# Two transformer blocks on one core: conditioning chunks regrouped between TensorE and VectorE, key copies first, unread products at the head

**Profiler page.** The page is one execution under the profiler, slowest core; times in us unless marked ns, Lnnn a source line. Parts: engine busy times, 40 slices in busy tenths (PEclk is TensorE's granted clock), DMA queues, the critical chain, the costliest instruction groups (busy, mean ns, idle before and its releaser), DMA issues.

```text
span 1416.4 us, 17548 instructions
## 1 busy us (share of the span) xinstructions
PE 1374.5 (97%) x6930; PEld 718.0 (51%) x6930; DVE 491.9 (35%) x1100; ACT 257.5 (18%) x477; POOL 20.2 (1%) x22
## 2 busy tenths in 40 slices
PE   8999999999999999999999999999989999999999
PEld 4655444444444444334333343334359874888843
DVE  4767112111211211111111111112164664967696
ACT  3552101110110111011110111101133434211100
POOL 0000000000000000000000000000000000003200
PEclk9999999999999999999999999999999999999999
DMA  9979999999999999999999999999999423754400
GB/s 327 409 294 364 422 428 428 427 428 428 428 429 427 429 428 428 429 429 428 429 428 428 429 428 429 429 428 428 419 395 375 173 95 121 236 171 157 155 22 30
DMA packets 80991, 496.38 MB, mean 350 GB/s; under 512 B 6289, under 2 KB 43878, under 8 KB 53330
## 3 DMA queue, kind: packets, MB, share of 16 engines
q1 hardware_dynamic: 80340, 494.70, 85.7%
q10 hardware_dynamic: 606, 1.06, 0.2%
HBM read 494.69 MB, written 1.05 MB: 350 GB/s over the span
## 4 chain that ended last, share of the span: by engine, by line
PE 72%; DMA 22%; DVE 4%; issue 1%; ACT 1%; SPq 0%; DVEq 0%; ACTq 0%
PE PS L1058 20%; PE PS L1084 12%; DMA ring<-in_w_gate_up_dram 11%; DMA qk<-in_w_gate_up_dram 8%; PE PS L1447 7%; PE PS L1043 6%; PE PS L1202 5%; PE PS L1490 5%; PE PS L1093 3%; DMA store<-in_w_gate_up_dram 3%; PE PS L883 2%; PE PS L1329 2%; PE PS L775 1%; PE PS L1070 1%; PE PS L754 1%
## 5 line engine op out<-in xcount | busy, mean ns | idle before, releaser
L1058 PE MATMUL PS<-ring,store 128*64 128x512 f32 x1360 | 300.8, 594 | 13.4 <-DMA ring<-in_w_gate_up_dram 13.0
L2331 DVE TENSOR_SCALAR store<-PS 128x512 f32<-128x512 f32 x32 | 22.1, 691 | 622.0 <-PE PS L1058 622.0
L1058 PEld LDWEIGHTS PS<-ring,store 128*64 128x64 f32 x1360 | 94.1, 137 | 207.3 <-issue 171.2
L1084 PE MATMUL PS<-ring,store 128*64 128x512 f32 x704 | 154.8, 592 | 0.0
L1043 PE MATMUL PS<-store,rows 128*128 128x64 f32 x1024 | 121.3, 272 | 0.2 <-DVE store L2308 0.2
L1043 PEld LDWEIGHTS PS<-store,rows 128*128 128x128 f32 x1024 | 119.7, 192 | 1.1 <-issue 1.1
L1700 ACT ACTIVATE store<-store 128x512 f32<-128x512 f32 x32 | 20.1, 629 | 449.8 <-DVE store L2331 449.8
L1084 PEld LDWEIGHTS PS<-ring,store 128*64 128x64 f32 x704 | 49.3, 137 | 90.7 <-issue 89.1
L1202 PE MATMUL PS<-ring,xc 128*128 128x240 f32 (+1 forms) x448 | 93.3, 366 | 0.1
L1202 PEld LDWEIGHTS PS<-ring,xc 128*128 128x128 f32 x448 | 83.7, 190 | 5.3 <-issue 0.4
L1058 PE MATMUL PS<-qk,store 128*64 128x512 f32 x336 | 75.9, 593 | 6.2 <-DMA qk<-in_w_gate_up_dram 6.2
(11 more groups left out here) (444 smaller groups left out, 1458.4 us busy)
## 6 DMA issues: line engine op xcount, KB each, us to landing
ring<-in_w_gate_up_dram SPq DMA_DIRECT2D x82, 2048.0 KB, 35.0
ring<-in_w_down_dram SPq DMA_DIRECT2D x43, 2048.0 KB, 37.1
qk<-in_w_gate_up_dram SPq DMA_DIRECT2D x20, 2048.0 KB, 37.5
ring<-in_w_gate_up_dram SPq DMA_DIRECT2D x28, 1024.0 KB, 5.6
ring<-in_w_ada_dram SPq DMA_DIRECT2D x24, 1024.0 KB, 14.9
store<-in_w_gate_up_dram SPq DMA_DIRECT2D x11, 2048.0 KB, 34.8
xc<-in_w_down_dram SPq DMA_DIRECT2D x10, 2048.0 KB, 36.4
store<-in_w_down_dram SPq DMA_DIRECT2D x10, 2048.0 KB, 37.7
```

What stands on the lines that cost most here:

```text
L1058: mm = pe.matmul(bank(b)[CAP * h:CAP * (h + 1), :], xg[:, k, :], w[:, b * FE + h * 512:b * FE + (h + 1) * 512], start=False, stop=(k == KD ...
L1084: mm = pe.matmul(bank(3)[CAP * h:CAP * (h + 1), :], lhs, w[:, (f % 2) * D + h * 512:(f % 2) * D + (h + 1) * 512], start=False, stop=(f == 7))
L2331: v.tensor_scalar(g_min, bank(0), LIMIT, None, ALU.min).then_inc(clipped, 1)
```

**Timings so far.**

- executions: 1414.79, 1417.64, 1418.2 us; median 1417.64
- profiled execution: 1418.23 us, its span 1416.4 us
- PE busy: 1374.5 us (97%)
- DVE busy: 491.9 us (35%)
- ACT busy: 257.5 us (18%)
- read from HBM: 494.69 MB, 350 GB/s over the span
- chain that ended last: PE 72%, DMA 22%, DVE 4%

**Reference program.**

```
h    = rmsnorm(x, g_attn_norm);  proj = h @ w_in            # block 1
mix  = [rmsnorm(pool_mixer(u)), rmsnorm(mla_attention(...))]
x    = x + mix @ w_out
x    = x + moe(rmsnorm(x))                                   # 32 experts, top 4
x    = rmsnorm(x, g_final)
...
mod  = c_2 @ w_ada_2 + b_ada_2                               # block 2: 6 x 1024 numbers
shift1, scale1, gate1, shift2, scale2, gate2 = split(mod)
x    = x + gate1 * (mixer(rms(x, g1) * (1 + scale1) + shift1) @ w_out)
x    = x + gate2 * ffn(rms(x, g2) * (1 + scale2) + shift2)
```

**Change tried.** It regroups the conditioning chunks and moves some edges of the order:

- **Groups and places.** Chunks come in the order g 0, 1, 2, 3. PE does 0 to 7 (g 0) and 20 to 23 (g 3): 0 and 1 where they were, 2 and 3 in the routing (6 and 7 stood there), 4 to 7 in the gap. The four products behind the key transposes are gone. VectorE does 8 to 19: the eight of g 1 as before and the four of g 2, each in two passes over 128 x 1024 into `scale_sum`. Four chunks leave SP's order ahead of the experts (`N_MOE` 14 for 18) and two times two stand in `AFTER` ahead of in2 chunks 6 and 7.
- **The gap.** `keep_ada(2)` now stands inside `rsqrt_by_act`, ahead of VectorE's wait for the square root. `turn_mod(0, 0)` follows `ada(4..7)` on PE, `keep_mod` and `norm_gain` for norm 1 stand ahead of `keep_cols`. In expert 0 they are gone.
- **In2.** `turn_mod(2, 2)` is gone; `sum_gate` and `sum_columns` come a chunk earlier; two of VectorE's new chunks follow the gates' steps (`add_ada(18)`, `add_ada(19)`); a second `sum_columns` (eight products) stands behind `turn_bias`.
- **First block.** VectorE copies the keys ahead of `pooled`; PE's `scores` of the first two heads wait for two of the four copies.
- **Head.** Seven products of zeros that nobody reads, once the first of three pieces of a memset is done.

```diff
+WARM = 7
-ADA_CHUNKS = [(g, k) for g in (0, 2, 1, 3) for k in range(0, KD, 1 if g < 2 else 2)]
+ADA_CHUNKS = [(g, k) for g in range(2) for k in range(KD)] + [(g, k) for g in (2, 3) for k in range(0, KD, 2)]
-ADA_SEGMENTS = (0, 6, 8, 12, 20, 24)
+ADA_SEGMENTS = (0, 2, 4, 8, 20, 24)
-N_OUT1 = N_KVB + 1 + 4
+N_OUT1 = N_KVB + 1
...
-         *("in2",) * 9)
+         "in2", "ada", "ada", "in2", "ada", "ada", *("in2",) * 7)
...
-ADA_DVE = range(12, 20)
+ADA_DVE = range(8, 20)
...
+            pe.wait_ge(dve_own, 1)
+            for _ in range(WARM):
+                pe.matmul(bank(0)[:, 0:P], mod[:, 0, 0:P], mod[:, 0, 0:P], start=True, stop=True)
             pe.wait_ge(sig["vec_in"], (len(VEC_FIRST) + 1) * 16)
...
-            for i in range(2, 6):
-                ada(i)
...
+                pe.wait_ge(sig["k_cols"], 2 if g < 2 else 4)
...
-            for i in range(8, 12):
+            for i in range(4, 8):
                 ada(i)
+            turn_mod(0, 0)
             pe.wait_ge(sig["z_ready"], 4)
...
-                if c == 2:
-                    turn_mod(2, 2)
-                if c == 4:
+                if c == 3:
                     sum_gate((6, 7))
...
             turn_bias()
+            pe.wait_ge(sig["ada_kept"], 3 + 12)
+            sum_columns(0, KD, scale_sum).then_inc(sig["mod_turned"], 1)
             in2(8, 0)
...
+            act.wait_ge(sig["mod_cols"], 2)
             keep_cols(lambda k: modg[:, k:k + 1], lambda k: modc[:, k:k + 1], base=4)
...
                 do.tell(mean, "root_in")
+                if meanwhile:
+                    meanwhile()
                 dve.wait_ge(sig["root_out"], do.told["root_in"])
...
-                         both, mean_z, rsqrt_tmp[:, 0:NT], "rows_ready")
+                         both, mean_z, rsqrt_tmp[:, 0:NT], "rows_ready", lambda: keep_ada(2))
             do.tell(v.tensor_scalar(rows[:, 0, :], rows[:, 0, :], both[:, 0:1], None, ALU.mult), "rows_ready")
+            keep_mod(0, 0)
+            norm_gain(0, 8, "norm1_g_2", "mod_cols")
...
+                dst, parts = (gate_shift, 1) if g == 1 else (scale_sum, 2)
+                for p in range(parts):
+                    w, c = slot(n)[:, p * SLOT // parts:(p + 1) * SLOT // parts], c_rep[:, k + p, 0:1]
...
+            add_ada(18)
             dve.wait_ge(sig["ff_ln"], 1)
...
             do.tell(v.tensor_tensor(logf, fg, logf, ALU.subtract), "gates_ready")
+            add_ada(19)
```

More of the change, by code:

```diff
@@ L111 @@
 N_AFTER = N_MOE + EXPERTS * SLOTS
-AFTER = ("ada", "ada", "ada", "ada", "in2", "in2", "ada", "ada", "in2", "ada", "ada", "in2", "ada", "ada", "in2", "ada", "ada",
-         *("in2",) * 9)
+AFTER = ("ada", "ada", "ada", "ada", "in2", "in2", "ada", "ada", "in2", "ada", "ada", "in2", "ada", "ada", "in2", "ada", "ada", "in2", "ada", "ada",
+         "in2", "ada", "ada", *("in2",) * 7)
 HALF_E = SLOTS // 2
@@ L982, in turn_mod @@
             def turn_mod(g, b):
-                pe.wait_ge(sig["ada_kept"], 3 if g else 2)
+                pe.wait_ge(sig["ada_kept"], 3)
                 for q in range(4):
@@ L1028, in _ @@
             add_x(4)
-            ada(6)
+            ada(2)
             pe.wait_ge(sig["routed"], 1)
@@ L2112, in _ @@
             do.tell(v.tensor_copy(k_rows[:, :, :, 0:NOPE], kv_rows[:, :, :, 0:NOPE]), "roped")
+            for b in range(4):
+                dve.wait_ge(sig["qk_turned"], 4 + b + 1)
+                do.tell(v.tensor_copy(qk_1[:, b, :, 1, :],
+                                      bank((0, 1, 4, 5)[b])[0:QK, :].rearrange("p (h t) -> p h t", h=2)), "k_cols")
             dve.wait_ge(sig["mix_done"], 2)
@@ L2371, in _ @@
             do.tell(v.tensor_copy(lists[:, 0:33], list_f[:, 0:33]), "lists_ready")
-            keep_mod(0, 3)
-            norm_gain(0, 8, "norm1_g_2")
             def half_expert(e):
@@ L2451, in add_ada @@
                 n = ADA_AT[i]
[L2452 removed]
+                g, k = ADA_CHUNKS[i]
                 dve.wait_ge(landed[slot_of(n)], 16 * LANDINGS[n])
[L2454 to L2464 removed]
+                dst, parts = (gate_shift, 1) if g == 1 else (scale_sum, 2)
+                for p in range(parts):
+                    w, c = slot(n)[:, p * SLOT // parts:(p + 1) * SLOT // parts], c_rep[:, k + p, 0:1]
+                    if k + p == 0:
+                        ins_ = v.tensor_scalar(dst, w, c, None, ALU.mult)
+                    else:
+                        ins_ = v.scalar_tensor_tensor(out=dst, in0=w, scalar=c, in1=dst, op0=ALU.mult, op1=ALU.add)
+                    if p < parts - 1:
+                        do.step(ins_)
+                do.tell(ins_, "ada_kept")
+                if (g, k) == (1, 0):
+                    do.step(v.tensor_tensor(dst[0:1, 0:D], dst[0:1, 0:D], gate_bias, ALU.add))
+            for i in range(8, 18):
                 add_ada(i)
[L2466 to L2468 removed]
             do.step(v.memset(conv_x[:, :, 0:3], 0.0))
@@ L2528, in _ @@
             do.tell(v.tensor_copy(bias_r[0:48, P:P + T], bank(7)[0:48, 0:T]), "bias_kept")
-            dve.wait_ge(sig["mod_turned"], 3)
+            dve.wait_ge(sig["mod_turned"], 2)
             a = VEC_ROWS["b_ada_2"][0]
-            do.tell(v.tensor_tensor(modc[:, 24:32], bank(0)[:, 0:8], vcol[:, a:a + 8], ALU.add), "mod_cols")
+            do.tell(v.tensor_tensor(modc[:, 24:40], bank(0)[:, 0:16], vcol[:, a:a + 16], ALU.add), "mod_cols")
+            norm_gain(1, 32, "norm2_g_2")
             heads = list(attention_heads(2))
```

68 lines of the change are left out of this document (25 added, 43 removed).

**Effect.** Change in run time: +0.47%.

The changed kernel takes 1424.19 us (median of 5, 1422.38 to 1428.04) against 1417.64 (1414.63 to 1420.08): ratio 1.0047, 95% interval 1.0035 to 1.0059, so slower by 6.5 us where 3.3 were worked out. Its profiled execution took 1423.76 us with a span of 1422.0, 5.6 us more than before. The forecast of 1421 was on the right side and the time lies in its range, but above the forecast's own case: it is beyond 1421.9, where the prediction lets "slower" begin.

What follows compares the result with a forecast made beforehand. Expert weight DMA, its start held by slots and PE's first-block progress, then PE behind the experts, were taken as bounds. Terms -0.4 + 2.5 + 1.25 = +3.3 us on 1418.2 gave 1421.5, median forecast 1421; range 1415 to 1424.5.

Steps and rivals of the forecast that it cites:

- the forecast's own case: Whole kernel: the forecast as worked out, 1421 us, 1419.5 to 1422.5 by its bounds; chance 0.57.
- line at 1421.9: Total time from which the result counts as slower (chance 0.33) and no longer as same (0.57).
- three signs of being wrong: Expert stream starting or ending over 1 us off; in2 row at half speed; PE waiting ahead of first scores.
- Rival 1: Gap, possibly head: idle pieces of PE lower the clock again, costing 2.5 us more, 1423.5 us; chance 0.12.
- Rival 2: In2: w_out_2 lands 1 to 3 us later than reckoned, PE waits at first scores; 1422 to 1424; chance 0.10.
- What bounds the kernel: Expert weight DMA, its start held by slots and PE's first-block progress; behind the experts, PE to the end.
- Rival 4: Experts: with 4 MB less in front the stream starts and ends 9.8 us earlier; 1411.5 us; chance 0.08.
- Head: Kernel start: seven unread products gain 0, as PE waits for w_in's DMA anyway; bounds 0 to -0.3 us.
- First block: Up to the output projection: without ada(2..5) PE gains little, VectorE setting the pace; -0.4 us, bounds +0.6 and -3.6.
- Gap: Behind the experts: transposes wait for VectorE's norm, which now waits for ada; +2.5 us, bounds +2.2 to +2.9.
- In2: In2 on PE: turn_mod(2, 2) goes, -0.60, a second sum_columns comes, +1.84; +1.25 us.
- Queue: DMA ahead of w_out_2: 4 MB more, landing 1104.2 to 1105.4, margin 0.4 to 1.6 us; cost 0.

Runs made afterwards that it cites:

- a_fill1: The changed kernel with 18 unread products in PE's idle time ahead of the first block's output projection; 1424.06 us, ratio 1.0043.
- a_three: The changed kernel with the edits of a_fill1, a_swap and a_gap together, without the products at the head; 1419.37 us, ratio 1.0006.
- a_all: a_three with 18 unread products behind the last scatter, ahead of PE's branch; 1420.72 us, ratio 1.0018.
- kernels b_: Follow-up kernels made from the kernel before the change, not from the changed one; medians from 1414.73 to 1420.68 us.
- a_gap: The changed kernel with keep_ada(2) moved behind the scaling of row tile 0 and turn_mod between the row tiles' transposes; 1424.81 us, ratio 1.0043.
- a_swap: The changed kernel with VectorE's scaling of the first out weights moved behind the copies of bias_r and the modulation columns; 1424.87 us, ratio 1.0043.
- a_nowarm: The changed kernel without its seven unread products at the head; 1423.0 us, ratio 1.0032.
- b_gapfill: The kernel before with 18 unread products behind the last scatter, ahead of PE's branch for overfull experts; 1415.95 us, ratio 0.9980.
- b_fill8: The kernel before with 8 unread products behind the last scatter, ahead of PE's branch for overfull experts; 1414.73 us, ratio 0.9978.

**Why the prediction was right in sign and short in size.**

By the prediction's own line at 1421.9 the result is "slower", to which it gave 0.33, and not "same", 0.57. Two of its three signs of being wrong were there: an expert stream that starts 2.0 us late, and a wait of PE ahead of the first pair of scores. The median lies 0.3 us inside the range, whose end was set for rivals 1 and 2; two of the five executions lie above it. That it is inside is in part luck.

*What bounds the kernel* held. The stream is slot-held: with 4 MB less in front, the DMA is idle from 96 to 105 us, and the stream starts no earlier. Rival 4 is out. Windows of the changed kernel, columns as above:

```profile
99.00:102.00 3.00, 3.00 (x11) 1.59 (x10) 0.92 (x6) 0.20 (x1) 0.00 (x0) 1.00 0.00 0
102.00:105.00 3.00, 3.00 (x14) 1.78 (x13) 2.66 (x7) 1.50 (x5) 0.00 (x0) 1.00 0.00 0
```

*Head*: 0 forecast, 0 found.

*First block*: here the forecast failed. It took -0.4 from VectorE's and ScalarE's times, which are right to 0.15 us, but left PE standing for 4.1 us and gave the products behind it their old 5.39 us. Rival 1 named this mechanism, and placed it at the gap and the head, and not at the place where the change itself made a long idle time. Measured: 8.06, 8.04, 6.82 and 6.98 us in four kernels with the idle time, 5.39 in every one where PE was kept busy (a_fill1, a_three and a_all, and the kernels b_, which have `ada` there). It is +2.0 at expert 0, outside the bounds of -3.6 to +0.6, and +0.9 at the last scatter of this execution.

*Gap*: right in mechanism. From `ada` to in2 it is 4.7 us, forecast 4.5; a_gap takes 1.9 of it back. The stage is +1.8 and not +2.5 because the clock came up sooner in this execution (`ada` 5.02 us, in a_swap 6.20): that it came out lower is luck.

*In2*: +1.25 forecast; kernels of the regrouped kind without a wait ahead of `turn_conv` take 62.65 (a_nowarm, a_swap) and 63.12 (a_three, in which `sum_gate` waits 0.20 us) against 61.30, +1.35 to +1.8.

*Queue*: the term that was 0 is 1.2 us. `w_out_2` landed at 1107.0, not at 1104.2 to 1105.4, and PE needs VectorE's copies at `turn_conv`, which waits for the same `bias_kept`, one microsecond before the first scores to which the margin was reckoned. It was issued 12.2 us later than before (1096.47 against 1084.26), of which 0.9 is the later end of the expert stream, which the forecast left out; the 4 MB make 11.3 here and 9.7 to 11.1 in the other regrouped kernels, forecast 9.8 to 10.6. There it landed between 1104.9 and 1107.2, so the wait runs from none (a_nowarm) to 2.1 us (a_gap). Rival 2 was the right one to name, and its chance was too small.

**What to carry to other kernels.**

When work leaves an engine, ask first what it kept busy: an instruction stream without products in it can cost more in the clock behind it than the products did. Where a wait is removed, look for the next transfer that PE meets earlier: gains in the gap were given back to `w_out_2` (a_gap) and to the gate chunks (a_all). And where an engine stands at a branch, see whether it waits for its instructions: 8 products that nobody reads, ahead of the branch, made the kernel before 0.2% faster, and the same 8 behind it 0.1% slower.

**What the runs showed of the hardware.**

- PE's idle time at a branch, 4.76 to 5.23 us in nine of ten programs without products ahead of it, is gone with 8 or with 18 ahead of it (four of four), and was gone in a_fill1 too, which has none. The Trainium skill's "Runtime: NRT & Kernel Launch", section "Instruction fetch mechanics", says that a taken branch to code outside the window of pages already fetched stalls until it has come by DMA; that fits the 16-KB block of the `instruction` queue: PE's start follows its coming by 1.48 to 1.52 us in nine of nine. That other instructions than products would move the block as well is not shown.
- Idle times of 4.1 us and of 4.8 us and more were followed by half-speed rows each time, and so was the 2.35 us ahead of `sum_gate` in a_all. The 2.08 us ahead of `turn_conv` in a_gap were not (eight transposes in 1.07 us, 1.04 before), nor single ones of 0.3 to 1.2 us, but three of 0.8 to 0.9 us in a row were once: in a_fill1's gap the sixteen row transposes behind them took 3.65 us for 1.97, which is rival 1 at the place that it named. How long the slow stretch lasts differs from run to run: the same 12 products lost 1.4 to 2.7 us.
- At the head the first eight products on `w_in` took 3.06 to 5.66 us, and the two kernels with the longest, a_fill1 and b_gapfill, have the heads of the changed kernel and of the kernel before, where they took 3.06. It goes with the clock: the first clock record in the trace, at full speed, comes at up to 9.96 us where they took 3.06 or 3.07, at 10.50 (b_fill8) where they took 3.52, and at 15.20 and 15.41 where they took 5.42 and 5.66. The 1.00 that the clock column shows ahead of that record is no measurement. Why the clock comes up late in some executions is not shown. This alone spreads the start of expert 0 by up to 2.6 us.
